# Chunk inverse kept once and transposed on TensorE, with rotary copies and turned panels moved

## What was changed

- The running inverse is kept once. At the start of each round two TensorE transposes (`turn`) put its transpose into one PSUM bank, and ScalarE copies that into the second half of `xx`. The second step then forms one product group in place of two, and VectorE adds 256 columns in place of 512.
- The first step writes to other quadrants: its input rows are given by the direction and its output rows by the half, over two banks. The matrices from `rw_blocks` and the level masks are laid out to suit.
- Of the 32 products of r and g, 16 stay ahead of the rounds, four at a time between the panel transposes, and one is given to each round after it. They share one bank, and ScalarE copies both at once in round 18.
- `rotate` moves from TensorE to ScalarE: copies of half tiles, one of them negated, written to the same PSUM banks.
- `mod_cols` transposes the two halves of a panel (one instruction each in place of two); VectorE sums the partial rows in a reduction of its own before adding the bias.

```diff
--- before.py
+++ after.py
@@ -103,8 +92,9 @@
         return (same & (a == d) & (b == 1 - d)).astype(np.float32)
 
-    parts = [level(l, d) for l in range(1, 6) for d in range(2)]
-    parts += [level(0, d) for d in (0, 1, 1, 0)]
+    first = (np.arange(P) < CH)[:, None]
+    parts = [np.where(first, level(l, 0), level(l, 1)) for l in range(1, 6)]
+    parts += [level(0, d) for d in range(2)]
     parts += [(r[:, None] == c[None]).astype(np.float32)]
...
@@ -1043,9 +1034,8 @@
                     if n >= 8:
                         pool.wait_ge(s_pp, 20 * it + n - 7)
-                    tt(am[:, n % 8, :, :, :].rearrange("p h d t -> p h (d t)"),
-                       dsb[:, :, n % 4, :, :].rearrange("p h d t -> p h (d t)"),
-                       lvm[:, n // 4:n // 4 + 1, :, :].rearrange("p o d t -> p o (d t)").broadcast_to([P, 2, 2 * CH]),
+                    tt(am[:, n % 8, :, :, :], dsb[:, :, n % 4, :, :],
+                       lvm[:, n // 4:n // 4 + 1, :].rearrange("p (a b) t -> p a b t", a=1).broadcast_to([P, 2, 2, CH]),
                        ALU.mult).then_inc(s_am, 1)
...
@@ -1126,8 +1116,8 @@
                     pe.wait_ge(s_mod, m)
                 for n in range(2):
-                    last = mm(ps[:, col_bank(m), COLS + 2 * n:COLS + 2 * n + 2], mrow[:, m % 2, n * P:(n + 1) * P], sel[:, :],
-                              start=True, stop=True)
+                    last = nc.tensor.transpose(ps[:, col_bank(m), COLS + n * P:COLS + (n + 1) * P],
+                                               mrow[:, m % 2, n * P:(n + 1) * P], ident)
                 last.then_inc(s_mcol, 1)
...
@@ -1212,14 +1202,6 @@
                     mm(ps[:, norm_bank(u, i), 0:u.cols], ones, u.sq[:, (q + k) % u.sq.shape[1], 0:u.cols], start=(k == 0),
                        stop=(k == len(u.tiles) - 1)).then_inc(s_sqused, 1)
-
-            def rotate(name, n):
-                r = rope_base[name] + n
-                v, kind = ropes[name][n]
-                if r >= 2:
-                    pe.wait_ge(s_roped, r - 1)
-                mm(ps[:, 4 + r % 2, 0:v.shape[1] * NL], rot64 if kind == 64 else rot128, v, start=True, stop=True)\
-                    .then_inc(s_rot, 1)
 
...
@@ -1290,11 +1272,16 @@
                     at = place["rw", 2 * it + n]
                     halves = panel_halves(ring_slot[at], 16 * ring_use[at], KT)
-                    if q >= 2:
+                    if x == 0 and it >= 1:
+                        pe.wait_ge(s_rwe, q)
+                    elif x == 1 and it >= 1:
+                        pe.wait_ge(s_rwe, q - 3)
+                    elif x == 2:
                         pe.wait_ge(s_rwe, q - 1)
+                    to = ps[:, m, :] if n == 0 else ps[:, 0, m * NL:(m + 1) * NL]
                     for k in range(KT):
                         halves.wait(m, k)
-                        last = mm(ps[:, m, 0:T - NC * n], halves.rows(k)[:, m * P:(m + 1) * P], h[:, k, NC * n:T],
+                        last = mm(to, halves.rows(k)[:, m * P:(m + 1) * P], h[:, k, NC * n:T],
                                   start=(k == 0), stop=(k == KT - 1))
...
@@ -1366,9 +1353,8 @@
                                     c = slice(tok * P + 64 * hf, tok * P + 64 * hf + 64)
                                     b, a = fbk[half_rows(hd), 0, d, c], far[half_rows(hd), d, 0, c]
-                                    at = tok * P + d * 64
-                                    last = mm(ps[half_rows(hf), 3 + 2 * x + hd, at:at + 64], b if x == 0 else a,
-                                              a if x == 0 else b, start=True, stop=True)
+                                    to, at = (d, tok * P + hf * 64) if x == 0 else (hf, tok * P + d * 64)
+                                    last = mm(ps[half_rows(to), 3 + 2 * x + hd, at:at + 64], b, a, start=True, stop=True)
                     last.then_inc(s_mat, 1)
...
@@ -1397,15 +1383,34 @@
                                 c = slice(NC + tok * P + 64 * hf, NC + tok * P + 64 * hf + 64)
                                 at = x * 256 + tok * P + d * 64
-                                last = mm(ps[half_rows(hf), 2 if hd else 7, at:at + 64], fbk[half_rows(hd), x, d, c],
+                                last = mm(ps[half_rows(hf), 2 if hd else 1, at:at + 64], fbk[half_rows(hd), x, d, c],
                                           far[half_rows(hd), d, 1, c], start=True, stop=True)
                 last.then_inc(s_rr, 1)
 
+            HEAD_FILL = 16
+
+            def turn(it, n):
+
+                if n < 4:
+                    pe.wait_ge(s_x0, 4 * it + n + 1)
+                else:
+                    pe.wait_ge(s_te, 20 * it + n - 3)
+                if n >= 1:
+                    pe.wait_ge(s_xt, 20 * it + n)
+                for hd in range(2):
+                    last = nc.tensor.transpose(ps[:, 7, hd * P:(hd + 1) * P],
+                                               xx[:, 0, n % 4, hd, :, :].rearrange("p d t -> p (d t)"), ident)
+                last.then_inc(s_tt, 1)
+
             def rw_invert(it, passes=iter(())):
 
                 def beside(n):
 
                     if n == 0:
+                        if it < 7:
+                            pe.wait_ge(s_rwe, 4 * it + 6)
+                        else:
+                            pe.wait_ge(s_lgate, 2)
                         rw_keys(it, 0)
...
@@ -1427,45 +1432,44 @@
                 rw_transpose(it, 0)
                 for q in range(1, 5):
-                    run(passes, 6)
+                    run(passes, HEAD_FILL // 4)
                     pe.wait_ge(s_tre, 5 * it + q)
                     rw_transpose(it, q)
                     if q == 2 and it >= 1:
                         rw_variance(it - 1)
-                run(passes)
                 pe.wait_ge(s_tre, 5 * it + 5)
+                turn(it, 0)
                 for n in range(21):
+                    if n < 19:
+                        turn(it, n + 1)
                     if n < 20:
                         tok = n % 4
                         pe.wait_ge(s_am, 20 * it + n + 1)
-                        if n < 4:
-                            pe.wait_ge(s_x0, 4 * it + n + 1)
-                        else:
-                            pe.wait_ge(s_te, 20 * it + n - 3)
-                        if n < 2:
+                        pe.wait_ge(s_xt, 20 * it + n + 1)
+                        if n == 0:
                             pe.wait_ge(s_dsb, 2 * it + 2)
                         else:
-                            pe.wait_ge(s_pe, 20 * it + n - 1)
-                        for i in range(4):
-                            for hf in range(2):
-                                r = half_rows(hf)
-                                last = mm(ps[r, 3 + n % 2, i * 64:i * 64 + 64], am[r, n % 8, i // 2, i % 2, :],
-                                          xx[r, 1, tok, i // 2, i % 2, :], start=True, stop=True)
+                            pe.wait_ge(s_pe, 20 * it + n)
+                        for hd in range(2):
+                            for d in range(2):
+                                for hf in range(2):
+                                    last = mm(ps[half_rows(hf), 3 + d, hd * 64:hd * 64 + 64], am[half_rows(d), n % 8, hd, hf, :],
+                                              xx[half_rows(d), 1, tok, hd, hf, :], start=True, stop=True)
                         last.then_inc(s_pp, 1)
                         beside(n)
+                        run(passes, 1)
                     if n >= 1:
                         m, tok = n - 1, (n - 1) % 4
                         pe.wait_ge(s_pe, 20 * it + m + 1)
                         if m >= 2:
                             pe.wait_ge(s_te, 20 * it + m - 1)
-                        for x in range(2) if m < 16 else (0,):
-                            for i in range(4):
-                                for hf in range(2):
-                                    r, at = half_rows(hf), x * 256 + i * 64
-                                    xt, mine = xx[r, 0, tok, i // 2, i % 2, :], pb[r, m % 2, i, :]
-                                    last = mm(ps[r, 5 + m % 2, at:at + 64], xt if x else mine, mine if x else xt,
-                                              start=True, stop=True)
+                        for i in range(4):
+                            for hf in range(2):
+                                r = half_rows(hf)
+                                last = mm(ps[r, 5 + m % 2, i * 64:i * 64 + 64], pb[r, m % 2, i % 2, i // 2, :],
+                                          xx[r, 0, tok, i // 2, i % 2, :], start=True, stop=True)
                         last.then_inc(s_dt, 1)
+                run(passes)
 
...
@@ -1668,27 +1672,11 @@
                 fast_panel("a_qk", j)
             for j in range(4):
-
-                def turn(n):
-
-                    if n in (2, 5):
-                        if j == 3 and n == 5:
-                            quarters_taken(by_panel["a_qk", 7])
-                        rotate("a", 2 * j + n // 3)
-
```

(115 more changed lines are left out.)

## The computation

```python
def apply_rope(x, cs):
    x1, x2 = jnp.split(x, 2, axis=-1)
    return jnp.concatenate([x1 * cos - x2 * sin, x1 * sin + x2 * cos], axis=-1)

mod = silu_c @ w_mod[l] + b_mod[l]                  # shift, scale, gate of each layer
cmod = silu_cc @ w_mod[l] + b_mod[l]

def wkv_scan(r, v, decay, k, a_in, b_in, s0, reverse):
    def step(S, inp):
        rt, vt, wt, kt, at, bt = inp
        sa = jnp.einsum('bhij,bhj->bhi', S, at)
        S = S * wt[:, :, None, :] + sa[..., None] * bt[:, :, None, :] + vt[..., None] * kt[:, :, None, :]
        return S, jnp.einsum('bhij,bhj->bhi', S, rt)
```

## Where the time went without the edit

| | before |
|---|---|
| measured, median of 3 (lowest to highest) | 3783.16 us (3781.85 to 3783.82) |
| the profiled execution's own time | 3783.16 us |
| its span | 3781.4 us |
| TensorE matmul (PE) | 3653.3 us, 97% |
| TensorE weight load (PEld) | 2751.1 us, 73% |
| VectorE (DVE) | 1550.1 us, 41% |
| ScalarE (ACT) | 681.4 us, 18% |
| GpSimd (POOL) | 190.6 us, 5% |
| mean granted TensorE clock | 0.987 |
| DMA | 490.16 MB, mean 130 GB/s |

### One profiled run, no edit

One profiled execution on the slowest core, in us unless ns is written; L12 is line 12 of the kernel. 1 busy time (PEld: TensorE's weight loads), 2 busy tenths in 40 slices (PEclk: granted clock), 3 DMA queues, 4 the chain that ended last, 5 costly groups with the idle time before them and its releaser, 6 DMA issues. The chain is left out here.

```text
span 3781.4 us, 68119 instructions
## 1 busy us (share of the span) xinstructions
PE 3653.3 (97%) x30170; PEld 2751.1 (73%) x30170; DVE 1550.1 (41%) x3013; ACT 681.4 (18%) x1613; POOL 190.6 (5%) x267
## 2 busy tenths in 40 slices
PE   5999999998999999999999999999999999999998
PEld 3488745655787676778847776677766687999998
DVE  2223356453334232212200351555555553666565
ACT  2100134220002122212100230222222221000000
POOL 0000000000000000000000000222211112000000
PEclk8999999999999999999999999999999999999999
DMA  9433222223442532365433333111111111544442
GB/s 383 174 148 152 105 92 105 104 89 149 185 169 87 212 134 76 148 245 206 160 139 141 112 112 120 51 48 48 48 47 48 48 58 69 183 170 171 169 168 112
DMA packets 73525, 490.16 MB, mean 130 GB/s; under 512 B 8448, under 2 KB 10496, under 8 KB 19472
## 3 DMA queue, kind: packets, MB, share of 16 engines
q1 hardware_dynamic: 70560, 462.45, 33.3%
q0 software_dynamic: 2672, 23.35, 1.6%
HBM read 481.57 MB, written 4.19 MB: 128 GB/s over the span
## 5 line engine op out<-in xcount | busy, mean ns | idle before, releaser
L1181 PE MATMUL ps<-h,w 128*128 128x256 f32 (+1 forms) x2496 | 853.0, 484 | 15.7 <-ACT h L1906 9.1
L1181 PEld LDWEIGHTS ps<-h,w 128*128 128x128 f32 x2496 | 461.5, 193 | 264.7 <-issue 226.7
L1297 PE MATMUL ps<-h,w 128*128 128x256 f32 (+1 forms) x1024 | 374.8, 500 | 1.3 <-issue 1.3
L1297 PEld LDWEIGHTS ps<-h,w 128*128 128x128 f32 x1024 | 180.6, 189 | 89.0 <-issue 69.3
L1466 PE MATMUL ps<-zone 64*64 64x64 f32 x4608 | 179.7, 220 | 5.2 <-issue 5.0
L2346 DVE TENSOR_TENSOR modc<-ps,bmod 128x4 f32<-128x4 f32 x72 | 11.4, 159 | 407.3 <-PE ps L1129 406.6
L1609 PE MATMUL ps<-h,zone 128*128 128x128 f32 (+1 forms) x1296 | 173.7, 287 | 0.0
L1175 PE MATMUL ps<-w,h 128*128 128x256 f32 x768 | 169.5, 380 | 0.2 <-DMA w<-in_w 0.2
L1466 PEld LDWEIGHTS ps<-zone 64*64 64x64 f32 x4608 | 163.1, 135 | 6.9 <-issue 5.5
L1609 PE MATMUL ps<-zone 128*128 128x128 f32 (+1 forms) x960 | 158.0, 314 | 9.8 <-DVE zone L2762 9.8
L1609 PEld LDWEIGHTS ps<-h,zone 128*128 128x128 f32 x1296 | 162.2, 192 | 4.9 <-issue 1.2
(11 more groups left out here) (462 smaller groups left out, 5199.1 us busy)
## 6 DMA issues: line engine op xcount, KB each, us to landing
w<-in_wm SPq DMA_DIRECT2D x128, 1024.0 KB, 7.0
w<-in_w SPq DMA_DIRECT2D x48, 1024.0 KB, 4.9
w<-in_we SPq DMA_DIRECT2D x34, 1024.0 KB, 5.0
w<-in_wi SPq DMA_DIRECT2D x34, 1024.0 KB, 5.0
w<-in_wrw SPq DMA_DIRECT2D x32, 1024.0 KB, 4.9
w<-in_wo SPq DMA_DIRECT2D x24, 1024.0 KB, 5.0
x_context<-in_wmg SPq DMA_DIRECT2D x24, 1024.0 KB, 6.0
w<-in_wbr SPq DMA_DIRECT2D x48, 512.0 KB, 4.6
```

The lines of the kernel that those rows point to most:

```text
L1181: last = mm(pass_psum(s, q), rows[:, n * P:(n + 1) * P], src[k], start=(k == 0), stop=(k == s.kt - 1))
L1297: last = mm(ps[:, m, 0:T - NC * n], halves.rows(k)[:, m * P:(m + 1) * P], h[:, k, NC * n:T], start=(k == 0), stop=(k == KT - 1))
```

## Timing with the edit

New time over old: 1.0114, so slower.

The changed kernel takes 3823.73 us (median of 4, 3811.87 to 3836.49) against 3782.51 us (median of 4, 3781.14 to 3783.82) for the kernel before: a ratio of 1.0114, 95% interval 1.0089 to 1.0139. It is 1.1% slower, 41 us. Its executions also spread more: 25 us against 3. The profiled one is the slowest of the four.

The account below looks back on a forecast made before the run. The prediction took TensorE to bound the kernel, busy for 97% of the span. It summed +23 us (inverse iterations), -18 (rotations) and -8 (panel turning) to about -3 us: 3779 us, range 3748 to 3812.

Parts of the forecast that it names:

- the credit for the rotations: Ahead of the branch: forty rotation instructions leave TensorE, 15.5 us and some 5 us of waits, net -18 us.
- TensorE bounds the rounds: Chunk inverse: TensorE, busy 97% of the span, sets the 1.40 us pace; VectorE's smaller updates buy nothing.
- The halved second step and the four-quadrant first step: Rounds: 16 of 32 second-step instructions go, 0.47 us a round in 16 of 20; first step 0.25 instead of 0.47 us.
- The transposes as excursions of their own: Rounds: two added transposes at 0.11 us each, plus 0.2 us for their excursion to the whole array.
- The product's excursion: Rounds: 0.3 us there and back with a product; first sixteen rounds 1.42 us beside the product, against 1.40.
- The last four rounds and the start of the rounds: Last four rounds 1.14 us against 0.93; two exposed ScalarE round trips at the start, about 1.5 us an iteration.
- The sum of the iteration: Chunk inverse: +0.3 + 0.8 + 1.8 = 2.9 us an iteration, +23 us over eight.
- The work ahead of the branch: Outside the inverse: -18 us from rotations leaving TensorE and -8 us from fewer turning instructions.
- The turned panels: 288 turning instructions become 144: about 0.15 us a panel over 56 panels not bound by loading, -8 us.
- The 5 us of waits: Rotations: some 5 us of waits leave TensorE along with the 15.5 us of instructions.
- a way to the slow side: Rounds: each of 300 excursions costs 0.15 us more than estimated, 45 us, giving 3825 us; slower had chance 0.33.

## Afterwards

### Why the prediction was wrong

The forecast was 3 us faster, at 3779 us; the kernel became 41 us slower. The main cause is the placing of the r and g products, one in each of sixteen rounds. With these products ahead of the rounds again and all else of the change kept, the kernel took 3752.98 us, 25 us less than the kernel before; with this placing alone put into the kernel before, it took 3826.55 us, 48 us more. So the placing costs 67 us in the changed kernel, in two ways. At the full clock each product is an excursion from quadrants to the whole array and back, 0.77 us against 0.43 us ahead of the rounds, and leaves a wait at the start of the rounds uncovered. And in rounds that also hold the transposes, TensorE's granted clock fell to half for a part of the branch.

The step that failed most is the clock, which the forecast put at nothing: it cost some 27 of the 44 us between the forecast and the measured difference (an estimate, worked out below). The price of the iterations at the full clock was 12 us too small, and the credit for the rotations some 5 us too large. At the full clock the kernel would have come out near 3797 us.

Point by point:

- **TensorE bounds the rounds.** Right. Before, VectorE waited 0.71 of each 1.40 us; after, its waits for the second step came to 238 us in all against 112, and nothing was won by the smaller updates.
- **The halved second step and the four-quadrant first step.** Right, and worth nearly what was forecast. Without products in them the rounds took 1.23 us where 1.40 was the pace; the first step's sixteen instructions were followed by the second step's after 0.29 us (forecast 0.25).
- **The transposes as excursions of their own.** Right in kind. The turn takes 0.36 us until the next group and 0.11 us more on the way to it (0.58 for a second step of 0.47), 0.47 in all; the forecast used 0.42.
- **The product's excursion.** The mechanism was right, its size too small: 0.3 us with the product, of which the row that it was read from shows 0.2 (the next quadrant group 1.06 us after two instructions worth 0.86). Measured is 0.34, and its parts are these: the product's first instruction starts 0.14 us after the quadrant group's stream has ended (0.39 instead of 0.25), its two instructions start 0.70 - 0.38 = 0.32 us apart and not 0.22, and the next group starts 0.1 us after that stream has ended. The Trainium skill's page "TensorEngine Tiling (Array Packing)", section Key Properties, says that changing the tiling mode drains TensorE. The trace agrees: 0.34 us for each pair of changes, whether one product or four stand between them, and 0.11 us in the first round, where the product stands directly ahead of the transposes and needs no pair of its own. The sum also had a slip: 0.94 + 0.2 + 0.3 is 1.44 us, not 1.42. The round measured beside its product is 2.00 - 0.43 = 1.57.
- **The last four rounds and the start of the rounds.** About right for the last four, too small for the start. A round without a product takes 1.23 us (forecast 1.14). Between the last panel transposes and the first quadrant group lie 2.68 us where 0.52 lay beside the products before; two turns are 0.4 of the 2.2 more, and the waits 1.7 (forecast 1.5).
- **The sum of the iteration.** The forecast was +2.9 us an iteration. From `rw_blocks` to the first full-array matmul of the recurrence an undisturbed iteration took 2530.20 - 2475.20 = 55.0 us, against 2542.73 - 2492.10 = 50.6 before: +4.4, or +35 us over eight if this one stands for all (iterations before ranged from 49.6 to 52.6). Here the terms were mis-sized by 12 us, most of it the rounds with a product, 1.57 in place of 1.42.
- **The clock.** The forecast had no term for it, and this is the larger part of the error. In the profiled execution the granted clock had a mean of 0.95 over the 885.5 us of the branch, some 95 us of it at 0.50 (1.2 GHz), against 1.00 (2.4 GHz) before; a round then takes 3.45 instead of 2.00 us. The branch grew by 74.5 us, of which 35 are the iterations at the full clock, so some 40 us are the clock's. The median execution was 13 us faster, which leaves 27. The four executions had 0.985, 0.981, 0.980 and 0.976 and took 3812, 3826, 3821 and 3836 us, so the clock goes with most of the spread. Each long fall stands at the start of an iteration's rounds, behind idle times of TensorE of 0.7 and 0.56 us; but the same idle times stand ahead of the rounds of the four iterations that kept the full clock there. With products moved into that idle time the clock still fell in three executions of eight. It did not fall with the transposes alone in the rounds (0.987 to 0.990), nor with the products alone, in the kernel before (0.986 to 0.990), though that one had an idle time of 0.73 us there. So in these runs it fell only where both stood in the rounds; which property of such rounds counts is open.
- **The work ahead of the branch.** Forecast -26 us, measured 2394.4 - 2372.9 = 21.5. The turned panels hold: between the projections the pair of full-array transposes takes 0.22 us where four instructions took 0.36, 0.14 a panel and -8 us for 56. The rotations were read from the wrong row: L1213, with 40 instructions, is the sum of squares of the heads, which the change leaves alone (it is there in the changed kernel too, 40 instructions on L1203). The rotations were on L1221, 42 instructions, 40 of them of 512 columns: 40 × 0.43 + 2 × 0.22 = 17.6 us, close to the 15.5 by luck. The 5 us of waits put to their credit belonged to the other line, and are still there with the products ahead of the rounds (5.5 us); that they are the missing part is likely, but the work ahead, which is the same in both, took 2368.5 us there and 2372.9 in the changed kernel, so a difference of this size is not settled.

Added up, -21.5 ahead of the branch, +35 in it at the full clock and +27 for the clock make 40.5 us; measured are 41. The other way round, against the kernel with the products ahead of the rounds (branch 807.9 us): by the rounds, fourteen excursions of 0.34, one of 0.11 and one of 0.29 make 41 us over eight iterations, and the uncovered start 8 × 0.96 = 8. But that kernel has stray idle times between its short rounds, 0.2 to 2.7 us an iteration, and rounds of 2.00 us hardly any, so the net is some 38 us; with the 40 of the clock that is the 77.6 us by which the branch of the profiled execution is longer. The clock's share was read from the traces and not isolated by a run. The forecast named a way to the slow side, each excursion dearer by 0.15 us, at 3825 us. That it is nearly the time measured is luck: it put all of it on the excursions and none on the clock.

### What to carry to other kernels

Filling gaps with independent work is not free when the filler uses TensorE in another shape: here each change from quadrants to the whole array and back cost 0.34 us, as much for four products as for one, and almost nothing where the filler stood directly beside the transposes, which use the whole array already (0.11 us; seen in one round of each iteration, not tried in the others). Many such changes can also cost clock, which a sum of durations does not show. A pipeline that is already bound by TensorE has no gaps to fill, so filler belongs ahead of it, in one block, above all where an exposed round trip to another engine waits to be covered. A saving in one step is also to be set against what the same step pays elsewhere: the inverse kept once won only 3 us in 811, even with no product in its rounds. And a row is tied to an operation by its line in the listing before it carries a term of a sum.

### What the runs showed of the hardware

- Sixteen 64x64 instructions on four quadrants start within 0.25 us; on the two diagonal ones, the second step, they take 0.47 us.
- The excursion to the whole array costs 0.34 us with the product beside it, in three kernels (from 1.23 to 2.00, from 1.40 to 2.17, and 2.06 for four products), and is the same for four products as for one. Directly ahead of the full-array transposes the product cost 0.11 us.
- The granted clock of the same program differed from one execution to the next, 0.976 to 0.985, and was steady within 0.004 where the rounds held only one of the two kinds of full-array work. In the profiled execution its four long falls to 0.50 began within 1.5 us of the first quadrant group of an iteration.
